# A seventh gather buffer for tile 1's experts, with the dot's output, the accumulator and the final norm's row in other places

### What does this kernel compute?

```python
def peer(h, w_q, sub_keys, u, v):           # in first_block, per block of 128 tokens
    ...
    def block(xb):
        ...
        experts = jnp.take_along_axis(cand_idx, top_i, axis=-1)      # 8 heads x 16 = 128 experts a token
        g = jax.nn.softmax(top_v, axis=-1)
        u_e = u[experts]
        v_e = v[experts]
        a = jax.nn.gelu(jnp.einsum('td,thkd->thk', xb, u_e).astype(jnp.float32), approximate=False)
        return jnp.einsum('thk,thkd->td', (g * a).astype(xb.dtype), v_e)
    return lax.map(block, tok).reshape(B, L, D)

def first_block(...):
    ...                                      # modulation, pooling, neighbourhood attention
        x = x + g2 * peer(h2, peer_wq[layer], peer_keys[layer], peer_u[layer], peer_v[layer])
    return rmsnorm(x, final_g)

def second_block(x, ...):                    # HGRN2 and sparse attention, merged, then an MLP and a gated embedding
    ...
        h = h + rms_norm(merged @ w_out[i], norm_post_mix[i])
        v = rms_norm(h, norm_pre_mlp[i])
        ff = jnp.square(jax.nn.relu(v @ w_up[i])) @ w_down[i]
        h = h + rms_norm(ff, norm_post_mlp[i])
        ...
    return h
```

### What was edited?

Tile 1's gathers get a seventh buffer, the 2048 elements a partition of `junk`. Until then `junk[:, 0, :]` took the product that the dot's instruction writes and nobody reads, and `junk[:, 1, :]` was the accumulator `summed`. The product now overwrites the key half of its own gather buffer. `summed` moves to the last 1024 elements below tile 1's own area, where the final norm's row `row1` had been, and its first write waits until tile 0's last value in that buffer has been read. `row1` moves to the first half of the third of the taken-over buffers, and so ScalarE issues its load at the end of tile 0's MLP, when the gathers through that buffer are done, instead of at the start of the second block. The seventh gather waits for all dots of tile 0, whose products still go to `junk`.

```diff
--- before.py
+++ after.py
@@ -35,7 +35,7 @@
 NKEYS = 128
 N_EXPERTS = NKEYS * NKEYS
 N_BUF = 10
-N_BUF1 = 6
+N_BUF1 = 7
 MLP_N = 16
 SLOTS = PEER_H * TOPK
 GROUP = 2
@@ -257,10 +257,11 @@
         keys = arena[:, KEYS_AT:ARENA]
         bufs = [arena[:, BUF_AT + n * UNIT:BUF_AT + n * UNIT + UNIT] for n in range(N_BUF)]
         TURN = (8, 9, 5, 6, 7)
-        bufs1 = [keys] + [bufs[n] for n in TURN]
+        bufs1 = [keys] + [bufs[n] for n in TURN] + [junk.rearrange("p t d -> p (t d)")]
         assert len(bufs1) == N_BUF1
-        summed = junk[:, 1, :]
-        row1 = arena[:, BUF_AT + 5 * UNIT - D:BUF_AT + 5 * UNIT]
+        summed = arena[:, BUF_AT + 5 * UNIT - D:BUF_AT + 5 * UNIT]
+        ROW1_BUF = 1 + TURN.index(5)
+        row1 = bufs1[ROW1_BUF][:, 0:D]
         diag = sb("diag", [P, 4, P])
         lbt = sb("lbt", [P, 6, C])
         ostat = sb("ostat", [P, 4, 16])
@@ -632,9 +633,11 @@
             for k in range(SLOTS):
                 if k == 0:
                     is_filled(pool, JOB["key", 7])
-                elif k < N_BUF1:
+                elif k <= len(TURN):
                     last = TURN[k - 1]
                     pool.wait_ge(freed[last], len(range(last, SLOTS, N_BUF)))
+                elif k < N_BUF1:
+                    pool.wait_ge(dots_ready, SLOTS)
                 else:
                     pool.wait_ge(freed1[k % N_BUF1], k // N_BUF1)
                 pool.indirect_dma_start(
@@ -1546,8 +1549,6 @@
                     beat(t, 2)
                     first_norms(0)
                     next_row(1)
-                    act.wait_ge(freed[4], len(range(4, SLOTS, N_BUF)))
-                    act.dma_start(row1, rows_in[0:1, :].broadcast_to([P, D])).then_inc(row1_loaded, 16)
                     beat(t)
                     take_turned("u_t", t, "pre_mix")
                 if t == 0:
@@ -1703,6 +1704,9 @@
                     fn(own.hid[:, k % 2, :], own.hid[:, k % 2, :], ACT.Square).then_inc(hid_ready, 1)
                     beat(t, 2)
                 load_root()
+                if t == 0:
+                    act.wait_ge(freed1[ROW1_BUF], len(range(ROW1_BUF, SLOTS, N_BUF1)))
+                    act.dma_start(row1, rows_in[0:1, :].broadcast_to([P, D])).then_inc(row1_loaded, 16)
                 take_sums("mlp", t, own.side)
                 for half in range(2):
                     is_emptied(act, JOB["mlp", t] + half)
@@ -2007,7 +2011,8 @@
             def second_dot(k):
                 dve.wait_ge(gathered1[k % N_BUF1], 16 * (k // N_BUF1 + 1))
                 dve.wait_ge(dots_ready, SLOTS + k)
-                v.scalar_tensor_tensor(junk[:, 0, :], bufs1[k % N_BUF1][:, 0:D], 1.0, x_nat_at(1), ALU.mult, ALU.mult,
+                key = bufs1[k % N_BUF1][:, 0:D]
+                v.scalar_tensor_tensor(key, key, 1.0, x_nat_at(1), ALU.mult, ALU.mult,
                                        accum_out=dots[:, 1, k:k + 1]).then_inc(dots_ready, 1)
 
             def second_value(k):
@@ -2015,6 +2020,7 @@
                 value, by = bufs1[k % N_BUF1][:, D:2 * D], factors[:, 1, k:k + 1]
                 dve.wait_ge(factor_ready, SLOTS + k + 1)
                 if k == 0:
+                    dve.wait_ge(freed[4], len(range(4, SLOTS, N_BUF)))
                     last = v.tensor_scalar(summed, value, by, None, ALU.mult)
                 else:
                     dve.wait_ge(freed1[(k - 1) % N_BUF1], (k - 1) // N_BUF1 + 1)
@@ -2151,8 +2157,8 @@
                     dve.wait_ge(dots_ready, 2 * SLOTS)
                     for half in range(2):
                         dve.sem_inc(emptied[bank_of[JOB["x_nat", 1] + half]], 1)
-                    link(v.tensor_tensor(junk[:, 0, :], summed, gate_row2, ALU.mult))
-                    v.tensor_tensor(res[:, 1, :], res[:, 1, :], junk[:, 0, :], ALU.add).then_inc(res_ready, 1)
+                    link(v.tensor_tensor(summed, summed, gate_row2, ALU.mult))
+                    v.tensor_tensor(res[:, 1, :], res[:, 1, :], summed, ALU.add).then_inc(res_ready, 1)
                 norm_gained(3, 0, t, res[:, t, :], res[:, t, :]).then_inc(res_ready, 1)
                 hat_of(4, t, own_of[t].hat3)
```

### Where does the old version spend its time?

How to read it: one execution, slowest core, us unless ns; L and a number is a source line. 1 busy time by engine, 2 the same in 40 slices (tenths; PEclk the granted TensorE clock), 3 DMA queues, 4 the chain that set the end, 5 groups by cost and what they waited for, 6 DMA issues and landing times. The chain is left out here.

```text
span 1565.2 us, 17793 instructions
## 1 busy us (share of the span) xinstructions
PE 1251.6 (80%) x6212; PEld 871.7 (56%) x6212; DVE 898.7 (57%) x1790; ACT 481.5 (31%) x1177; POOL 284.4 (18%) x295
## 2 busy tenths in 40 slices
PE   6998899998778847756856656877689997988996
PEld 3887576653323317655733523654359994746772
DVE  1866367577799856679969876544432534511001
ACT  2103432333323325334434732211132233611112
POOL 0121013344434432223212231221100000000000
PEclk6999899999999988978878877999989999999998
DMA  9991049999999998999998999999958665366883
GB/s 349 374 340 64 28 159 426 427 426 427 426 427 427 427 397 338 426 404 372 398 422 369 371 362 386 405 425 425 410 210 302 214 213 217 108 210 247 294 310 122
DMA packets 71987, 512.00 MB, mean 327 GB/s; under 512 B 8144, under 2 KB 8288, under 8 KB 10976
## 3 DMA queue, kind: packets, MB, share of 16 engines
q0 software_dynamic: 40400, 290.46, 45.3%
q1 hardware_dynamic: 30496, 216.78, 36.7%
q10 hardware_dynamic: 1008, 3.67, 0.7%
HBM read 509.83 MB, written 1.05 MB: 326 GB/s over the span
## 5 line engine op out<-in xcount | busy, mean ns | idle before, releaser
L1004 PE MATMUL bank<-arena,diag 128*128 128x512 f32 x512 | 240.9, 620 | 51.1 <-ACT diag L1485 51.1
L1029 PEld LDWEIGHTS bank<-act_t,ring 128*128 128x128 f32 x2048 | 245.4, 200 | 45.5 <-issue 38.5
L1029 PE MATMUL bank<-act_t,ring 128*128 128x128 f32 x2048 | 249.4, 283 | 26.0 <-DMA ring<-in_weights 20.3
L2010 DVE SCALAR_TENSOR_TENSOR junk<-arena,bank 128x1024 f32<-128x1024 f32 x128 | 155.7, 1216 | 122.3 <-DMA arena<-in_experts,arena 122.0
L640 POOL DMA_INDIRECT arena<-in_experts,arena x128 | 129.9, 1015 | 431.2 <-DVE junk L2021 398.4
L1004 PEld LDWEIGHTS bank<-arena,diag 128*128 128x128 f32 x512 | 97.2, 197 | 187.0 <-issue 107.3
L2004 DVE SCALAR_TENSOR_TENSOR junk<-arena,bank 128x1024 f32<-128x1024 f32 x128 | 154.1, 1220 | 71.0 <-DMA arena<-in_experts,arena 67.4
L616 POOL DMA_INDIRECT arena<-in_experts,arena x128 | 127.7, 998 | 300.8 <-PE bank L1004 176.2
L2021 DVE SCALAR_TENSOR_TENSOR junk<-arena,junk 128x1024 f32<-128x1024 f32 x127 | 162.5, 1280 | 5.9 <-ACT arena L1505 5.8
L1039 PE MATMUL bank<-ring,act_t 128*128 128x256 f32 x576 | 131.1, 387 | 9.9 <-DMA ring<-in_weights 9.7
L1095 PE MATMUL bank<-ring,arena 128*128 128x512 f32 x256 | 116.0, 596 | 14.9 <-DMA ring<-in_weights 13.4
(11 more groups left out here) (284 smaller groups left out, 1609.5 us busy)
## 6 DMA issues: line engine op xcount, KB each, us to landing
ring<-in_weights SPq DMA_DIRECT2D x203, 1024.0 KB, 6.7
arena<-in_ada_weights POOLq DMA_DIRECT2D x16, 1024.0 KB, 7.9
arena<-in_experts,arena POOLq DMA_INDIRECT x256, 14.5
row<-in_rows_in ACTq DMA_DIRECT2D x6, 512.0 KB, 3.8
arena<-in_rpb POOLq DMA_DIRECT2D x4, 512.0 KB, 14.3
res<-in_x SPq DMA_DIRECT2D x1, 1024.0 KB, 10.6
arena<-in_ctx_in SPq DMA_DIRECT2D x1, 1024.0 KB, 9.4
arena<-in_keys_in POOLq DMA_DIRECT2D x1, 1024.0 KB, 8.4
```

Source lines behind the costliest of these rows:

```text
L1004: last = mm(bank(j), diag[:, k % 4, :], bufs[k % N_BUF][:, D + half * 512:D + half * 512 + 512], start=(k == 0), stop=(k == SLOTS - 1))
L1029: last = mm(b[:, at + m * P:at + m * P + P], w[:, c, m * P:m * P + P], act_t[:, c, t * P:t * P + P], start=(c == 0), stop=(c == C - 1))
L2010: v.scalar_tensor_tensor(junk[:, 0, :], bufs1[k % N_BUF1][:, 0:D], 1.0, x_nat_at(1), ALU.mult, ALU.mult, accum_out=dots[:, 1, k:k + 1]).th ...
```

### What were the times without the change?

| | us |
|---|---|
| median of 3 runs | 1575.87 (1572.7 to 1577.41) |
| the profiled execution's own time | 1566.96 |
| its span in the trace | 1565.2 |
| PE busy (matmul) | 1251.6 (80%) |
| DVE busy (VectorE) | 898.7 (57%) |
| ACT busy (ScalarE) | 481.5 (31%) |
| POOL busy (GpSimd) | 284.4 (18%) |
| PE weight loads, overlapping PE | 871.7 (56%) |
| HBM read | 509.83 MB, 326 GB/s over the span |

### What happened to the run time?

Run time went down by 0.65%.

The changed kernel takes 1564.1 us (median of 8 runs, 1555.18 to 1571.63) against 1574.24 us (8 runs, 1571.1 to 1577.41): ratio 0.9935, 95% interval 0.9909 to 0.996, so 10 us faster, with an interval of about 6 to 14 us.

The account below looks back on a forecast made before the run. Gathers waiting for freed buffers behind VectorE's sums and VectorE's dots waiting for rows take turns as limits; three holes nearly whole (at most 7.5 us) and a few shallow dips in part give 7 to 9 us: 1567 us, range 1557 to 1576.

Parts of the forecast that it names:

- the three holes in the transfers: Slices at 580 to 600, 820 to 840 and 900 to 920 us, 215, 306 and 307 GB/s; worth at most 7.5 us.
- One more gather lands in each hole, 2.5 us each: Tile 0's second block beside tile 1's gathers: the seventh buffer lets one more 1 MB gather land per hole, 2.5 us.
- It gives nothing in the full stretches themselves: Where transfers are already full at 425 GB/s (1100 to 1120 us), the seventh buffer gives nothing.
- the full stretch behind a hole is 2.5 us shorter: Full transfers behind each hole: shorter by the extra gather landed in it, 1 MB, 2.5 us at 425 GB/s.
- VectorE's own work hides most of the shallow dips.: Dips like 720 to 740 us (354 GB/s): perhaps as much again as the holes' 7.5 us, mostly hidden by VectorE's work.
- The norm's row is loaded some 15 us ahead of its use, at no cost on the path: End of tile 0's MLP: half a megabyte, about 1.2 us, loaded some 15 us before use at 1137.70 us; no cost.
- The other side, weights starved by the extra gather and 6 us lost: Attention: the extra gather takes transfers from weights, TensorE waits, some 6 us lost, 1582 us; slower given 0.08.

### Why the prediction came out in sum, and which of its steps failed

The kernel became 10.1 us faster (1574.24 to 1564.1 us, ratio 0.9935, 0.9909 to 0.996); 7 to 9 us were forecast, 1567 us (the upper end of these) in a range of 1557 to 1576. That the sum is so near is in part luck: of the three holes in the transfers that it was made of, only the first shows a gain, and the largest single piece that the runs show, 4.7 us at the MLP of tile 0, was not among its terms.

**The main cause.** It is the depth of the gathers, seven buffers instead of six, and about half of the gain is made in one place. With all the other moves of the change and six buffers the kernel took 0.9989 of the time before (0.9971 to 1.0008). With the seventh buffer only for gathers 84 to 127 it took 0.9969 (4.9 us); for gathers 42 to 127, 0.9951 (7.7 us); for gathers 0 to 41 alone, 0.9985 (2.4 us). The buffer used late pays at the MLP of tile 0, where transfers are full and the last dot sets the end of the block. In the three traces with six buffers there, the time from the MLP's first down matmul to the last dot was 145.5, 146.6 and 146.4 us, with 28 gathers issued in it; in the four with seven, 141.6, 141.9, 141.0 and 141.3 us, with 27. The means are 146.2 and 141.5 us, 4.7 us apart. One gather more has landed when the full stretch begins, so that one fewer of the gathers that come 4.93 us apart there is left ahead of the last dot. The rest of the gain is not placed stretch by stretch. A part of it may go with TensorE's granted clock: the timed runs of the change had a mean of 0.922, those of the kernel before 0.917 and 0.919 in the two later sets of runs. In a straight line through all the timed runs, each kernel's kept apart, 0.01 more clock goes with 4.3 us less, so by this estimate 1 to 2 us of the 10.

**"One more gather lands in each hole, 2.5 us each": right in kind, mis-sized and misplaced.** The prediction took three holes in the transfers (slices at 580, 820 and 900 us, with 215 to 307 GB/s of the full 425) as worth 2.5 us each, nearly whole. Only the first one filled in part (215 to 250 GB/s). At 820 and 900 us the rate was no higher after (306 to 290, 307 to 265 GB/s; with six buffers and all the other moves it was 280 and 301). So these holes do not close. How the runs read is that seven full buffers stand in such a hole instead of six, which pays where VectorE waits for gathers in the stretch behind it and nothing later takes the lead away; hole by hole this isn't shown. The early lead agrees with it: TensorE's level products (L1135) started 106.9 and 106.8 us from tile 1's first dot in the two traces of the change, 107.7 us with the buffer for gathers 0 to 41 alone, and 111.8 to 112.9 us in the four with six buffers there. But with the buffer early and not late only 2.4 us of the lead were kept in the end (0.2 to 4.4 us by the interval). Where the rest goes between 690 and 985 us is open: traces of like kernels differ by 3 us there, as much as what is looked for.

**"It gives nothing in the full stretches themselves", and the full stretch behind a hole is 2.5 us shorter: right of the rate, but the price failed.** The rate in the MLP did not rise, as forecast (windows of the stretch before and after, the DMA share and GB/s last):

```profile
985.00:1135.00 150.00, 112.09 (x586) 74.99 (x585) 76.25 (x94) 23.42 (x83) 27.71 (x28) 0.99 1.00 418
```

```profile
985.00:1135.00 150.00, 115.08 (x597) 76.84 (x595) 76.41 (x96) 27.14 (x89) 26.69 (x27) 0.99 1.01 419
```

But the price of a gather in it was wrong. Gathers and weights share this stretch one to one: from 1020 to 1110 us 18 gathers and 18 weight units of 1 MB are issued, before and after; 2 MB in 4.93 us is 425 GB/s, and a dot comes every 4.93 us. So a gather that is there beforehand takes about one period of 4.93 us off the road to the last dot (4.7 us measured), and not the 2.5 us of its own megabyte. The Trainium skill's page "DMA: Bandwidth & Descriptors" (Queues, rings and completion order) says that each DMA engine goes round robin between the queues that have work; the trace agrees, with 18 weight units beside 18 gathers. A deeper queue alone does nothing here: in this stretch (1020 to 1110 us) a gather takes 16.5 us to land with six buffers and 21.4 us with seven, one period more, at the same rate.

**"VectorE's own work hides most of the shallow dips."** With the seventh buffer from gather 42 on the kernel gained 2.8 us more than with it from gather 84 on (0.9951 against 0.9969); between the two lie the dips and holes from about 735 to 905 us. But the intervals overlap, and the timed runs of the first had the higher granted clock (a mean of 0.923 against 0.919), which by the straight line above makes up about 1.6 us of the 2.8. The step is neither shown nor refuted.

**"The norm's row is loaded some 15 us ahead of its use, at no cost on the path": no cost, but not by that margin.** ScalarE issues the load in order, behind its gelu for the last two dots, and so at 1130.17 us (its timeline in the changed kernel):

```profile
1129.93 0.20 ACT L1505 ACTIVATE arena<-arena 128x2 f32<-128x2 f32 x1 [7.75 <-DVE arena L2015]
...
1130.17 0.33 ACTq L1709 DMA_DIRECT2D arena<-in_rows_in  x1
1130.37 0.28 ACT L1508 ACTIVATE arena<-arena 128x1 f32<-128x1 f32 x1
1130.66 1.28 ACT L1324 ACT_TABLE_LOAD   x1
```

The row is tile 1's, and its first reader is the norm product at 1147.3 us, 17 us later. The product that the prediction took for it (1137.70 us before, 1134.92 us after) belongs to tile 0's MLP and reads another row. It comes 6.26 us behind the last dot before and after, and the kernel with all the moves and six buffers took 0.9989 of the time.

**The other side, weights starved by the extra gather and 6 us lost: not seen in the sum.** TensorE's matmuls waited 52.6 us for weights in the stage before and 53.9 us after. A part of it shows at the products at L1181 (or its line, about 795 us), where they waited 10.2 to 11.7 us in the three traces with seven buffers at that point and 7.7 to 9.2 us in the four with six; some of the early lead may go there. There is a sign of it in the MLP too: its last down matmul starts 141.5 us after the first before (985.9 to 1127.4 us) and 143.2 us after (987.1 to 1130.3 us). It is still done when ScalarE, held by the last dot, comes to read it, so nothing is lost. But the room is nearly used up: the last of these matmuls ended 6.8 us ahead of ScalarE's reading before (1128.03 and 1134.85 us) and 1.2 us ahead after (1130.90 and 1132.07 us), so by this estimate one gather fewer still would bring no more than about 1.2 us there.

### What carries over to other kernels?

Here the deeper prefetch hardly filled the holes in the transfers, one of three in part. What could be placed of its worth was one more finished transfer carried into the full stretch behind. Price it there: by how much sooner the last consumer comes when one of its transfers is missing from the shared stretch (the period of the alternation, not the bytes alone), and only in the stretch whose end sets the path. The lead won further ahead counted little here (2.4 us in the end, of 4 to 5), and a run with the extra buffer only late shows in one step what is worth having.

### What was not expected of the hardware?

From six to five buffers costs 33 us (ratio 1.0197), from six to seven gains 10: the price of a buffer is far from linear. With five the transfers ran at 345 GB/s between 700 and 800 us, where the two kernels with six gave 391 and 400.
